# Turns of the identity ahead of TensorE's waits in a hybrid decoder layer

## The diff under test

TensorE gets transposes of the 128 x 128 identity whose results nobody reads; they are written to PSUM banks that later work overwrites. In each of the first eight prompt units there are nine: two ahead of the wait for the weights in the rounds 0, 1 and 3, and one ahead of each of three waits in the product with the values. In sample attention eight stand ahead of the wait for each unit's exponentials, and the wait for the bank moves ahead of them. At the router's end 40 stand ahead of the turn of the last rows. At the head of the experts 40 stand ahead of the turn of the first block's rows, and 24 between it and the first product.

```diff
--- before.py
+++ after.py
@@ -1645,7 +1645,7 @@
 
         @block.tensor
         def _(pe):
-            cmp_at = P + 256 + 8
+            cmp_at, PACED = P + 256 + 8, 8
 
             def query(u, rows=slice(0, P)):
                 t, g = divmod(u, GRP)
@@ -1679,10 +1679,17 @@
                                          start=False, stop=(i == 1))
                 last.then_inc(s_sc[b], 1)
 
+            def pace(bank, at, n):
+
+                for _ in range(n):
+                    pe.transpose(ps[:, bank, at:at + P], ident, ident)
+
             def to_key_major(u, r):
                 k = NR * u + r
                 if k >= 2:
                     moved(pe, k - 2)
+                if u < PACED and r in (0, 1, 3):
+                    pace(TURN + k % 2, 0, 2)
                 if r == 0:
                     pe.wait_ge(s_pc, u + 1)
                     for h in range(KVH):
@@ -1701,11 +1708,15 @@
                 if u >= 1:
                     pe.wait_ge(s_oc, u)
                 nb = u // GRP + 1
+                if u < PACED:
+                    pace(OUT, 0, 1)
                 moved(pe, NR * u)
                 for h in range(KVH):
                     pe.matmul(ps[64 * h:64 * h + 64, OUT, 0:P], vc[0:NCMP_P, NSEQ, h * HD:(h + 1) * HD], pTc[0:NCMP_P, h, :],
                               start=True, stop=True)
                 for b in range(2):
+                    if u < PACED:
+                        pace(OUT, (1 + b) * P, 1)
                     moved(pe, NR * u + 2 * b + 1)
                     moved(pe, NR * u + 2 * b + 2)
                     c0 = (C_KS, C_KW)[b] + P
@@ -2063,10 +2074,12 @@
             def turn_weights(i):
                 for r in range(4):
                     n = number[("p", i, r)]
+                    take_bank(n)
                     if r == 0:
+                        for _ in range(8):
+                            pe.transpose(ps[:, T0 + n % 3, 0:P], ident, ident)
                         pe.wait_ge(s_es, i + 1)
                         pe.wait_ge(s_ew, i + 1)
-                    take_bank(n)
                     if r == 0 and i > 0:
                         pe.wait_ge(s_pv, i)
                     s, w = ss[i % 2], ws[i % 2]
@@ -2488,6 +2501,9 @@
             pe.wait_ge(s_res, NT - 1)
             table(0)
             table(1)
+            pe.wait_ge(s_ht, NT - 1)
+            for _ in range(40):
+                pe.transpose(ps[:, 0, 0:P], ident, ident)
             turn_rows(NT - 1)
             route(NT - 1)
             ranks(NT - 2)
@@ -3037,8 +3053,15 @@
                 last.then_inc(s_ob, 1)
 
             pe.wait_ge(s_ones, 1)
+            def pace(n):
+
+                for _ in range(n):
+                    pe.transpose(ps[:, GB, 0:P], ident, ident)
+
+            pace(40)
             turn_rows(0, first=True)
             nb, nb1, nb2, _ = used_blocks(pe)
+            pace(24)
             gate(0, 0)
             up(0, 4)
             turn_rows(1, first=True)
```

## The computation

```python
def nsa_attend(q, qpos, gates, kc, vc, cmp_end, sel_k, sel_v, win_k, win_v, win_pos):
    ...
    p_c = masked_softmax(s_c, m_c, -1)
    o_c = jnp.einsum('qhgn,nhd->qhgd', p_c, vc.astype(jnp.float32))
    ...
    return gates[..., 0:1] * o_c + gates[..., 1:2] * o_s + gates[..., 2:3] * o_w

def moe_ffn(h, w_router, b_router, w_gate, b_gate, w_up, b_up, w_down, b_down):
    ...
    logits = (h @ w_router).astype(jnp.float32) + b_router.astype(jnp.float32)
    top_logit, top_idx = lax.top_k(logits, TOP_K)
    top_w = jax.nn.softmax(top_logit, axis=-1)
    ...
    def expert_block(args):
        tok, e = args
        xb = h_pad[tok]
        gate = jnp.minimum(xb @ w_gate[e] + b_gate[e], SWIGLU_LIMIT)
        up = jnp.clip(xb @ w_up[e] + b_up[e], -SWIGLU_LIMIT, SWIGLU_LIMIT)
        return ((up + 1.0) * gate * jax.nn.sigmoid(SWIGLU_ALPHA * gate)) @ w_down[e] + b_down[e]
    ...
```

## Baseline

| | before |
|---|---|
| time, median of 3 runs | 1797.66 us (1794.21 to 1801.90) |
| profiled execution, its own time | 1793.24 us |
| its span | 1791.4 us |
| TensorE matmul busy | 1676.5 us (94%) |
| VectorE busy | 1425.4 us (80%) |
| ScalarE busy | 1100.7 us (61%) |
| mean granted TensorE clock | 0.969 |
| TensorE's share of the chain that ended last | 62% |

### Its profile

How to read it: one execution, slowest core, us unless ns; L and a number is a source line. 1 busy time by engine, 2 the same in 40 slices (tenths; PEclk the granted TensorE clock), 3 DMA queues, 4 the chain that set the end, 5 groups by cost and what they waited for, 6 DMA issues and landing times.

```text
span 1791.4 us, 27066 instructions
## 1 busy us (share of the span) xinstructions
PE 1676.5 (94%) x9038; PEld 1301.8 (73%) x9038; DVE 1425.4 (80%) x1362; ACT 1100.7 (61%) x1050; POOL 333.1 (19%) x309
## 2 busy tenths in 40 slices
PE   4999978888998599999999999999999999999996
PEld 2777767555554378888888888888888888888884
DVE  4422564576427799999999999999999999999997
ACT  4212343454433467777777777777777777777773
POOL 0000012300101012223223222322222232223211
PEclk9999989699999689999999999999999999999999
DMA  9454543620226579999999999999999999999993
GB/s 348 168 184 164 119 147 110 217 89 14 83 74 200 219 282 353 382 372 375 377 375 375 374 375 376 375 375 376 377 370 381 377 378 372 387 368 375 388 347 125
DMA packets 114598, 516.08 MB, mean 288 GB/s; under 512 B 25870, under 2 KB 47710, under 8 KB 62058
## 3 DMA queue, kind: packets, MB, share of 16 engines
q1 hardware_dynamic: 101082, 483.48, 71.5%
q0 software_dynamic: 12800, 29.45, 6.0%
q10 hardware_dynamic: 656, 2.36, 0.3%
HBM read 502.75 MB, written 31.09 MB: 298 GB/s over the span
## 4 chain that ended last, share of the span: by engine, by line
PE 62%; DVE 1%; DMA 1%; ACT 0%; issue 0%; SPq 0%; POOL 0%; DVEq 0%; POOLq 0%; ACTq 0%
PE banks L2979 58%; PE banks L2987 3%; PE banks L2965 1%; DMA ffn_rows<-weighed,block_rows 0%; DMA routing<-in_g_final 0%; DVE arena L3278 0%; DVE split L3181 0%; PE banks L3034 0%; ACT split L3093 0%; DVE arena L3271 0%; DVE arena L3270 0%; SPq L2899 0%; POOL wait_taken L2917 0%; DVEq L2845 0%; DVE gates L3194 0%
## 5 line engine op out<-in xcount | busy, mean ns | idle before, releaser
L2979 PE MATMUL banks<-split 128*128 128x512 f32 x4608 | 1075.7, 392 | 1.1 <-DVE split L3181 1.1
L2979 PEld LDWEIGHTS banks<-split 128*128 128x128 f32 x4608 | 860.2, 188 | 186.0 <-issue 7.2
L3181 DVE TENSOR_TENSOR split<-expert_buffers,split 128x2048 fp32r<-128x2048 f32 x384 | 864.7, 2284 | 41.7 <-ACT split L3093 39.5
L3093 ACT ACTIVATE split<-expert_buffers 128x2048 fp32r<-128x2048 f32 x384 | 733.2, 1918 | 217.6 <-PE banks L2979 212.2
L2917 POOL TENSOR_TENSOR wait_taken<-routing 128x1 f32<-128x1 f32 x62 | 76.3, 1231 | 811.9 <-PE banks L2987 464.6
L2940 POOL DMA_INDIRECT ffn_rows<-weighed,block_rows x31 | 107.7, 3473 | 4.8 <-issue 4.8
L662 PE MATMUL banks<-w_in_high,hT_high 128*128 128x476 f32 x192 | 75.9, 395 | 4.8 <-DVE hT_low L498 4.8
L3185 DVE TENSOR_TENSOR split<-banks,split 128x1024 fp32r<-128x1024 f32 x64 | 77.7, 1215 | 0.7 <-ACT split L3096 0.7
L662 PE MATMUL banks<-w_in_high,hT_low 128*128 128x476 f32 x192 | 73.3, 382 | 0.0
L3096 ACT ACTIVATE split<-banks 128x1024 fp32r<-128x1024 f32 x64 | 64.5, 1008 | 6.1 <-PE banks L2987 6.1
L573 DVE COPY arena<-banks 128x476 f32<-128x476 f32 x12 | 7.8, 654 | 70.0 <-PE banks L662 69.9
(11 more groups left out here) (400 smaller groups left out, 1710.1 us busy)
## 6 DMA issues: line engine op xcount, KB each, us to landing
expert_buffers<-in_w_gate SPq DMA_DIRECT2D x128, 1024.0 KB, 7.6
expert_buffers<-in_w_up SPq DMA_DIRECT2D x128, 1024.0 KB, 18.3
expert_buffers<-in_w_down SPq DMA_DIRECT2D x128, 1024.0 KB, 7.7
arena<-in_w_ada SPq DMA_DIRECT2D x16, 1024.0 KB, 4.8
w_in_landing<-in_w_in SPq DMA_DIRECT2D x5, 1904.0 KB, 9.0
arena<-in_w_ada SPq DMA_DIRECT2D x4, 2048.0 KB, 19.4
arena<-in_x_prompt SPq DMA_DIRECT2D x8, 512.0 KB, 11.4
arena<-in_cache_cmp SPq DMA_DIRECT2D x32, 128.0 KB, 2.8
```

Of the source, the lines that this page charges most:

```text
L2979: last = pe.matmul(ps[:, bank + c, :], x[:, kt * P:(kt + 1) * P].bitcast(F32R), wt.bitcast(F32R), start=(m == 2 and kt == 0 and x is xs[0] ...
L3093: act.activation(high[:, j % RING_Q].bitcast(F32R), v, ACT.Copy).then_inc(s_high, 1)
L3181: dve.tensor_tensor(rest[:, j % RING_Q].bitcast(F32R), v, high[:, j % RING_Q], ALU.subtract).then_inc(s_rest, 1)
```

## Measured

Run time stayed within half a per cent, up by 0.32%.

| | before | after |
|---|---|---|
| time, median of 20 runs each | 1797.65 us (1793.72 to 1804.53) | 1804.17 us (1796.27 to 1810.64) |
| ratio, 95% interval | | 1.0032 (1.0019 to 1.0045) |
| profiled execution, its own time | 1793.24 us | 1805.54 us |
| its span | 1791.4 us | 1803.7 us |
| TensorE matmul busy | 1676.5 us | 1698.6 us |

The kernel became 0.32% slower, 5.8 us by the ratio. The mean clock did rise: the medians over the timed runs are 0.973 after (20 runs) and 0.965 in 34 runs of the kernel before; the profiled execution before, with 0.969, has one of the highest clocks of its kind. The two profiled executions lie 12.3 us apart, about twice the difference of the medians, so single profiles are read here stage by stage, and beside those of the experiments.

A forecast was written before the change was run, and what follows sets the result against it. TensorE was taken to bound the kernel nearly everywhere after the projections. Terms of +1 (prompt units), +4 (sample attention), -1 (router's end) and +4 us (experts' head) made +8 us, less a little: 1804.5 us, range 1795 to 1814 us.

The forecast's parts named there:

- Sample attention: Sample attention: the weights' turns began with no idle time before them, so eight turns ahead of each cost fully: +4 us.
- Head of the experts: Start of the experts: 40 turns delay the first rows 7 us; half clock (2 us) and slack come back: +4 us.
- a clock dip behind the overflow products: In the experts, near 662 us: a clock dip that may go, for which a little was taken off the sum.
- Prompt units: Eight prompt units: turns outside waits cost some 4 us, about 3 us of half clock comes back: +1 us.
- Router's end: End of the router: 40 turns (5.3 us) fill a 5.55 us wait; faster chain, but prefetches keep DMA full: -1 us.
- The strongest way to the other side: Head and prompt units: turns raise the clock within microseconds, waits hide them: about 1788 us; chance of faster 0.14.

## Review

### Why the prediction was right in its sum, and where it missed

The prediction was 1804.5 us, slower by 7 us; 1804.17 us was measured, and the interval of the ratio is 3.4 to 8.1 us. **The main cause is work added to paths that had no slack: 32 turns in sample attention, whose stage grew by 3.4 us (2.9 us in the time with these turns alone, interval 0.9 to 4.9), and 40 turns ahead of the first block's rows at the head of the experts, which hold the chain of rounding and splitting back by about 4 us (in the time 5.0 us with the 40 alone, 2.7 to 7.2, and 2.9 us with these 40 and the 24 behind the rows, 0.2 to 5.4).** The higher clock that they bought gave back less than that. That the sum came so close is in part luck: the prompt units' term was too high and the router's too low, and the prices of a single turn and the moment at which the clock rises were off in ways that offset each other (below).

- **Sample attention, forecast +4 us: the mechanism held, the size was a little high.** The step was that the weights' turns began with no idle time ahead of them, so that what is put there is paid in full. Eight turns moved the weights' turns by 0.87 us and not by the 1.05 us that such a group's row shows: the row's time overlaps the next one's (the turns begin at 470.94 us and last 1.09 us, those of the weights begin at 471.86 us). Four times 0.87 is 3.5 us; the stage's mean over profiles with and without the turns moved by 3.4 us. TensorE's waits in the stage (1.9, 1.9, 0.7, 0.4 and 0.2 us) are the same to a tenth with the turns and without, and none is at the place of the turns.

- **Head of the experts, forecast +4 us: right in the delay and near in size, wrong in what takes the edge off it.** The step was that the rows' data is there already and 40 turns delay them by 7 us. They did by 7.09 us, though not as priced: 26 turns at 0.21 us and 14 at 0.11 us, where 18 at 0.25 and 22 at 0.13 were forecast; the clock rose later and each turn was cheaper. TensorE's later wait for a split ended 32.2 to 32.5 us into the stage in the three profiles with the 40 (mean 32.3), and 27.5 to 29.0 us into it in the five without (mean 28.2): +4.2 us. Some 3 us of the 7.09 come back, as forecast, but not as forecast by 2 us of clock and some slack. About 2 us never reached VectorE: in the kernel before, it was busy with the first quarter until 629.5 us, 3.9 us into the stage, and took up the rows only then. With the 40 it began the rows' split 8.8 to 9.2 us into the stage, 5.0 to 5.4 us later. The clock gave back little: with 24 more turns behind the rows the first 24 products took 5.6 us instead of 7.2, and the wait for the split still ended at 32.15 and 32.37 us, against 32.47 with the 40 alone. The last microsecond lies in how ScalarE and VectorE work off the quarters, and was not taken apart. That the delay of the rows is the cause, and not TensorE's time, is shown by placing turns elsewhere: 24 turns behind the rows alone left that wait at 27.7 us and the stage at 1165.5 us. The 40 in front alone gave 32.5 us, all of the effect.

- **What follows the head.** The prediction took a little off for a clock dip behind the overflow products (the 40 narrow products that follow the first block's) that might go. It did not. It is in seven of eight profiles, with the head's turns and without, and moves the time from the end of the wait to the third turn of a block between 19.8 us (no dip) and 22.8 us. This stretch has a mean of 22.3 us in the three profiles with the 40 and 21.3 us in the five without, with values of both kinds up to 22.8; whether the turns lengthen it or chance does, these profiles cannot say. The whole stage takes 1170.5 to 1172.5 us with the 40 and 1165.4 to 1168.5 us without, +5.4 us in the mean.

- **Prompt units, forecast +1 us: missed in sign, small.** The step was that half of the turns falls outside of waits and costs 4 us, against 3 us of half clock returned. The turns ended the half clock 6.5 to 16 us into the stage instead of 26 to 34 us, in every profile. The stage gained 0.7 us in the mean, and the time with these turns alone was 0.9994 of before (0.9984 to 1.0004). What failed is the price of the turns. Cut at TensorE's turns of a unit's outputs, the stage divides in four. Up to the first such turn it takes 13.3, 14.0 and 16.6 us with the added turns and 13.3 to 13.5 us without: +1.2 us in the mean. The next three units, which the half clock covers in full or in large part without the added turns and not at all with them, take 18.5 us instead of 20.7 to 22.3 us: -3.2 us, the clock's return less what 27 turns cost. The three after them run at the full clock in both, and take 21.0 us instead of 19.7: +1.3 us, the price where there is nothing to gain. The rest is the same to 0.1 us. So at the full clock nine turns cost 0.35 to 0.56 us in a unit with two key blocks, and 0.08 us in one with a single block (5.85 against 5.77 us); for all eight units this makes about 2 us, an estimate, where 4 were forecast. The return is small as well: a unit with one key block took 6.82 us at the half clock throughout and 5.77 us at the full one.

- **Router's end, forecast -1 us: too hopeful, and wrong in its reason.** The step was that the 40 turns just fill the wait of 5.55 us and the chain behind them then runs faster. They ran past the wait: the last rows are turned 1.1 us after VectorE has them ready (0.5 us in the kernel without the head's turns), and 0.06 us after it where no turns stand there. Behind them the chain is faster by 1.1 us (from that turn to TensorE's first work in the experts it is 25.5 and 25.7 us with the turns and 26.5 to 26.8 us without). From VectorE's end to the experts this leaves 26.5 and 26.2 us, against 26.5 to 26.8 us: a gain of 0.1 and 0.5 us. Nor was the gain held down by prefetches that keep the DMA engines busy, as was argued. The next stage began 5.7 us after the last store was issued, before and after (at 619.93 and 626.26 us), so what was gained in the chain of computation was passed on whole. It was small because the clock did not stay up: it was full from 603.3 to 610.1 us only, 3.7 us beyond the start of the rows' turn, and all of the 1.1 us had been gained by the second group of the table's products behind that turn (614.98 us, before 608.65). From there both kernels take 17.0 us to the experts, both at the half clock. What a clock that stays up would be worth there was not tested.

- **The sum.** The parts timed alone make 2.9 (head) + 2.9 (sample) - 1.1 (prompt units) = 4.7 us, against 5.8 us for the whole, with intervals of about 2 us on each; the router's turns were not timed alone. The kernel with everything but the head's turns measured 4.5 us (2.3 to 6.6), more than its parts add up to, and the difference is open. By stages the profiles give 5.4 + 3.4 - 0.7 - 0.3 = 7.8 us, inside the interval of the whole. The prediction had 4 + 4 + 1 - 1 = 8 us less a little. The errors of the single terms are below what the times separate; only the stages of the eight profiles show them.

The strongest way to the other side was that the turns raise the clock and hide in waits. Neither half came true in full. The clock rose early in the prompt units, for 7 us at the router's end, and at the head only 5.5 us after the turns began. Of the turns, those in sample attention did not hide at all, those at the head stood behind a wait and not in front of one, and those at the router's end ran past the end of theirs.

### What to carry to other kernels

Dummy work is free only in front of a wait that the profile shows at that very place and only up to its length at the clock that it gets (40 turns took 5.3 us in the plan and 5.7 us at the router's end, part of them at the half clock); an average idle share of the engine is no licence. In front of the first work of a stage, whose data is there, it delays everything that other engines do with the result: 40 turns ahead of the rows held the chain back by 4 us, and 24 behind them moved nothing in the trace (in the time 2.3 us, 0.0 to 4.9, so a small cost is not excluded). Before paying for a higher clock, work out from two like units at either clock what the stage gains by it; here a doubled clock was worth 1 us in a unit of 7.

### What the runs showed of the hardware

**Turns alone raised the clock.** Windows of the changed kernel (busy time of TensorE, its weight loads, VectorE, ScalarE and GpSimd, then granted clock, DMA share and GB/s); from 631.93 to 639.0 us TensorE does nothing but turns of the identity:

```profile
632.00:636.00 4.00, 4.00 (x19) 4.00 (x20) 2.29 (x1) 1.54 (x1) 2.06 (x1) 0.50 0.02 5
636.00:640.00 4.00, 4.00 (x31) 3.88 (x29) 0.00 (x0) 0.00 (x0) 0.00 (x0) 0.82 0.74 242
```

The clock went from 1.2 to 2.4 GHz at about 637.4 us, in the midst of the 40 turns: from there on one turn began every 0.11 us, up to there every 0.21 us. In the two other kernels with the same 40 it rose 5.1 and 4.6 us after the first of them. The Trainium skill, in "TensorE: Matmul & The Clock Gate", part 4 on the PE-mode transpose, says that the full clock does not engage for transpose mode, which does not count as busy in the same way. For these float32 turns, which the trace lists as matmuls, the trace disagrees, and it decides.

**The clock also fell without a long wait.** After the change TensorE was busy with the table's products from 598.54 us on and went straight into the 40 turns at 600.76 us, after waits of 1.11 and 0.32 us. Yet the clock fell at about 599.9 us, 0.9 us ahead of the turns: the window up to 600 us has a mean of 0.99, the window from there one of 0.59, and the next 1.00 again:

```profile
596.00:600.00 4.00, 2.57 (x35) 2.22 (x34) 3.76 (x15) 1.30 (x2) 0.00 (x0) 0.99 0.09 37
600.00:604.00 4.00, 4.00 (x24) 4.00 (x24) 3.69 (x11) 2.97 (x6) 0.00 (x0) 0.59 0.01 2
604.00:608.00 4.00, 3.57 (x32) 3.26 (x30) 3.65 (x15) 0.55 (x3) 0.00 (x0) 1.00 0.42 90
608.00:612.00 4.00, 2.87 (x35) 2.47 (x35) 3.69 (x17) 1.29 (x5) 0.00 (x0) 0.77 0.95 391
```

It rose at about 603.3 us, during the turns, and fell again at about 610.1 us, in the router's small products with waits of 0.2 to 0.7 us between them. The kernel with everything but the head's turns shows the same: down at 600.1, up at 603.5 and down at 610.3 us. In the six kernels without turns at this place the clock fell at 594 to 601 us and stayed at 1.2 GHz into the experts' stage. What was bought with the turns lasted 7 us.

**The same code draws different clocks.** Without turns prompt attention came to stay at the full clock only after 26 to 34 us, and in one of five profiles there was a stretch at the full clock in between. The Trainium skill, in "TensorE: Matmul & The Clock Gate", part 1 on the clock gate, says that how long a kernel stays at the low clock is run-variable; the profiles here agree. In prompt attention, whose stage spreads by 1.5 us over five profiles of the same code, and at the head of the experts, where it is 3 us, one pair of profiles cannot price an effect of 1 us; eight profiles, cut into stages and units, bring it within reach.
